# A modulation row between a head block's maximum and its combination, a new count of rows per slot, and the last vector turned earlier

### What does this kernel compute?

```python
ada = silu(c) @ w_ada + b_ada                       # (2048) @ (2048, 6*2048)
sh_m, sc_m, gt_m, sh_f, sc_f, gt_f = split(ada, 6)
h = rms_norm(x, g_pre_mix) * (1 + sc_m) + sh_m
y = token_mixer(h, ...)      # h @ w_in -> differential attention (8 heads) || gated linear attention -> @ w_out
x = x + gt_m * rms_norm(y, g_post_mix)
h = rms_norm(x, g_pre_ffn) * (1 + sc_f) + sh_f
y = hier_moe(h, ...)         # route to 2 of 32 experts: silu(h@w1) * (h@w3) @ w2
x = x + gt_f * rms_norm(y, g_post_ffn)
# one head block of the attention:
s = q @ k.T / 8 + bias;  p = softmax(s);  o = (p[0] - lam * p[1]) @ v
```

### Which lines change?

A row of `w_ada` (the last of its slot) now stands between a head block's maximum and its combination, which becomes an item of its own (`soft`); the other rows of the slot stand ahead of the head block, as all of them did. The counts of rows change: 57 rows instead of 50 lie in the 28 slots, 34 instead of 28 of them in slots 4 to 19, where the head blocks are; slots 8 and 16 hold none. `partial` of vector 2 moves from slot 10 to slot 8, that of vector 3 from slot 20 to slot 16, while `mod` of the two stands in slots 11 and 20. The `partial` of vector 5 moves from between the sums T2 and T4 to a place ahead of the first `prod`, and its `mod` from behind product 4 to behind product 3.

```diff
-ADA_IN = [1, 1, 1, 1, 2, 2, 2, 2, 2, 2, 0, 2, 2, 2, 2, 2, 2, 2, 2, 0, 3, 3, 3, 2, 1, 2, 2, 2, 4, 4, 3, 3]
+MOD_AFTER = {2: 7, 3: 16}
+ADA_IN = [1, 1, 1, 1, 3, 3, 3, 3, 0, 2, 2, 2, 3, 3, 2, 2, 0, 2, 2, 2, 3, 3, 3, 2, 2, 2, 2, 2, 2, 2, 2, 1]
@@ schedule()
         beside[last + 1].append(("partial", m))
-        beside[last + 2].append(("mod", m))
-    for n in range(64):
-        if ada_slot(n) < SLOTS:
-            beside[ada_slot(n)].append(("ada", n))
-    for j in range(ATT + 3):
-        beside[ATT_FROM + j].append(("att", j))
+        beside[max(last + 2, ATT_FROM + MOD_AFTER[m])].append(("mod", m))
+    for s in range(SLOTS):
+        here = [("ada", n) for n in range(64) if ada_slot(n) == s]
+        j = s - ATT_FROM
+        if 0 <= j < ATT:
+            here[-1:-1] = [("att", j)]
+            here.append(("soft", j))
+        elif 0 <= j < ATT + 3:
+            here.append(("att", j))
+        beside[s] += here
@@
+        if w == 3:
+            here += [("partial", 5)]
         out += here
     out += [("prod", 0), ("mix", "T1"), ("prod", 1), ("mix", "C11"), ("mix", "T3"), ("prod", 2),
-            ("mix", "T2"), ("partial", 5), ("prod", 3), ("mix", "T4"), ("prod", 4), ("mod", 5), ("mix", "U2"), ("prod", 5), ("prod", 6)]
+            ("mix", "T2"), ("prod", 3), ("mod", 5), ("mix", "T4"), ("prod", 4), ("mix", "U2"), ("prod", 5), ("prod", 6)]
@@ vector: the head block's second half, unchanged in itself, is now the item "soft"
-                        dve.wait_ge(p_exp, i + 1)
-                        if i:
-                            dve.wait_ge(pdT_ps, i)
-                        ...
+                elif kind == "soft":
+                    i = item[1]
+                    nk = P * (head_block(i)[1] + 1)
+                    dve.wait_ge(p_exp, i + 1)
+                    if i:
+                        dve.wait_ge(pdT_ps, i)
+                    link(V.reciprocal(st[:, 13:14], st[:, 11:12]))
+                    link(V.scalar_tensor_tensor(out=st[:, 14:15], ...))
+                    V.scalar_tensor_tensor(out=pd[:, 0:nk], ...).then_inc(pd_sb, 1)
```

More of the change, by code:

```diff
@@ L1445, in _ @@
                         V.tensor_reduce(st[:, 8:10], sc[:, :, 0:nk], axis=AX.X, op=ALU.max, negate=True).then_inc(p_max, 1)
-                        dve.wait_ge(p_exp, i + 1)
-                        if i:
-                            dve.wait_ge(pdT_ps, i)
[L1450 to L1453, removed]
+                elif kind == "soft":
[5 more added lines that the diff above has]
+                    link(V.reciprocal(st[:, 13:14], st[:, 11:12]))
+                    link(V.scalar_tensor_tensor(out=st[:, 14:15], in0=st[:, 13:14], scalar=lamv[:, 5:6], in1=st[:, L0(i):L0(i) + 1], op0=ALU.mult, op1=ALU.mult))
+                    V.scalar_tensor_tensor(out=pd[:, 0:nk], in0=pr[:, 1, 0:nk], scalar=st[:, 14:15], in1=pr[:, 0, 0:nk],
+                                           op0=ALU.mult, op1=ALU.add).then_inc(pd_sb, 1)
                 elif kind == "kv":
```

### What does the profiler show before the change?

The page is one execution under the profiler, slowest core; times in us unless marked ns, Lnnn a source line. Parts: engine busy times, 40 slices in busy tenths (PEclk is TensorE's granted clock), DMA queues, the critical chain, the costliest instruction groups (busy, mean ns, idle before and its releaser), DMA issues.

```text
span 1451.5 us, 18871 instructions
## 1 busy us (share of the span) xinstructions
PE 1215.2 (84%) x7389; PEld 558.7 (38%) x7390; DVE 770.1 (53%) x1094; ACT 210.5 (15%) x489; POOL 57.4 (4%) x76
## 2 busy tenths in 40 slices
PE   4899999999999989867676777776766679999977
PEld 3578775744444443322222222222222223333322
DVE  5777387887887765522343233323432345555525
ACT  3010131223111041100000000000100011111102
POOL 1000300111100020000000000000000000000020
PEclk9999999999999999987998888888888899999989
DMA  9999979799999799999999999999999999999995
GB/s 355 388 390 378 320 286 405 304 401 374 403 410 372 309 394 427 430 432 430 432 430 433 433 430 433 431 433 431 430 432 433 433 430 433 431 433 432 429 428 242
DMA packets 81652, 583.50 MB, mean 402 GB/s; under 512 B 5376, under 2 KB 30256, under 8 KB 56912
## 3 DMA queue, kind: packets, MB, share of 16 engines
q1 hardware_dynamic: 74256, 564.41, 94.0%
q10 hardware_dynamic: 5808, 14.85, 2.7%
q0 software_dynamic: 1552, 3.75, 0.9%
HBM read 579.30 MB, written 3.69 MB: 402 GB/s over the span
## 4 chain that ended last, share of the span: by engine, by line
DMA 42%; PE 33%; issue 2%; DVE 1%; ACT 0%; POOL 0%; SPq 0%; ACTq 0%; DVEq 0%
DMA stream<-in_w 42%; PE ps L1050 9%; PE ps L818 4%; PE ps L1106 4%; PE ps L951 3%; PE ps L1006 2%; PE ps L1057 2%; PE ps L909 2%; PE ps L1000 2%; PE ps L914 1%; PE ps L918 1%; PE ps L1012 0%; PE ps L1124 0%; PE ps L876 0%; PE ps L886 0%
## 5 line engine op out<-in xcount | busy, mean ns | idle before, releaser
L1050 PE MATMUL ps<-stream,wk 128*32 128x512 f32 x2304 | 327.0, 705 | 186.0 <-DMA stream<-in_w 185.2
L1573 DVE TENSOR_TENSOR acc<-ps,acc 128x2048 f32<-128x2048 f32 x37 | 84.8, 2291 | 382.2 <-PE ps L1006 382.2
L1050 PEld LDWEIGHTS ps<-stream,wk 128*32 128x32 f32 x2304 | 74.3, 125 | 422.4 <-issue 341.2
L818 PE MATMUL ps<-stream 128*128 128x512 f32 x320 | 141.0, 594 | 0.0
L1106 PE MATMUL ps<-stream,cst 128*32 128x512 f32 x1152 | 131.5, 595 | 9.7 <-DMA stream<-in_w 9.7
L711 PE MATMUL ps<-stream 128*128 128x256 f32 x512 | 113.9, 381 | 6.3 <-DVE stream L1179 2.3
L711 PEld LDWEIGHTS ps<-stream 128*128 128x128 f32 x512 | 97.2, 191 | 26.4 <-issue 8.2
L1057 PEld LDWEIGHTS ps<-cst,wk 128*128 128x128 f32 x576 | 74.0, 201 | 66.4 <-issue 66.4
L1006 PE MATMUL ps<-wk,cst 32*128 32x512 f32 x592 | 89.8, 678 | 0.8 <-ACT wk L1913 0.8
L1196 DVE SCALAR_TENSOR_TENSOR wk<-stream,cc,wk 128x768 f32<-128x768 f32 (+1 forms) x90 | 83.5, 928 | 11.2 <-DMA stream<-in_w_ada 8.6
L818 PEld LDWEIGHTS ps<-stream 128*128 128x128 f32 x320 | 59.4, 190 | 68.6 <-issue 68.5
(11 more groups left out here) (291 smaller groups left out, 1161.7 us busy)
## 6 DMA issues: line engine op xcount, KB each, us to landing
stream<-in_w SPq DMA_DIRECT2D x87, 4096.0 KB, 42.1
stream<-in_w_ada SPq DMA_DIRECT2D x64, 1024.0 KB, 8.2
stream<-in_w SPq DMA_DIRECT2D x16, 2048.0 KB, 11.9
stream<-in_w_in SPq DMA_DIRECT2D x7, 4096.0 KB, 16.1
stream<-in_w_ada SPq DMA_DIRECT2D x64, 384.0 KB, 9.9
stream<-in_w_ada SPq DMA_DIRECT2D x16, 512.0 KB, 10.1
stream<-in_w_in SPq DMA_DIRECT2D x4, 2048.0 KB, 13.4
stream<-in_w_out SPq DMA_DIRECT2D x2, 4096.0 KB, 16.6
```

The costliest lines, as they stand in the source:

```text
L818: last = nc.tensor.matmul(bank(fill % 2), hT[:, k, P * half:P * half + P], w[:, k, :], start=(k == 0), stop=(k == KD - 1))
L1050: last = nc.tensor.matmul(bank(1 + m)[32 * g:32 * g + 32, :], xe[:, k + g, :], w13[m][:, k + g, :], start=(k == 0), stop=(k == KD - 4))
L1573: V.tensor_tensor(y4, ps[:, b0:b0 + 4, :], y4, ALU.add).then_inc(ysum_sb, 1)
```

### How long did it take before?

| | us |
|---|---|
| median of 3 runs | 1453.21 (1452.81 to 1454.11) |
| the profiled execution, its own time | 1453.37 |
| its span in the trace | 1451.5 |
| TensorE (PE) busy | 1215.2 |
| VectorE (DVE) busy | 770.1 |
| ScalarE (ACT) busy | 210.5 |

### Did it help?

Run time went up by 1.9%.

The changed kernel takes 1480.18 us (median, 1478.84 to 1483.3) against 1453.04 us before: 27.1 us more, ratio 1.0188 with a 95% interval of 1.0175 to 1.0201. The span of the profiled execution is 1479.1 us for 1451.5 us.

The account below looks back on a forecast made before the run. TensorE sets the pace up to 517 us, the expert weights' DMA from 592 us. About 7 us of lateness, perhaps a microsecond more, and as much off for vanished waits: 1453.2 + 6.5 = 1459.7 us, range 1454.0 to 1464.0.

Parts of the forecast that it names:

- the first stall: Slot 6: head block 1, combined behind rows 8 and 9 at 240.7 us, makes TensorE stall about 3.9 us.
- A further 3 us up to head block 4: Slots 6 to 8: VectorE, at 8.8 us a slot, has block 4 at 267.7 us; TensorE then about 7 us late.
- Slots 12 and 13 may add a microsecond: Slots 12 and 13, later in the head-block slots: a possible further delay of about a microsecond.
- Below a microsecond elsewhere: Other places: waits of below a microsecond vanish, taking off as much as slots 12 and 13 may add.
- No slack to give the delay back: TensorE up to 517 us: nothing there has slack to return the delay of about 7 us.
- Nothing from hiding the exponential: Head blocks: VectorE's 0.94 us wait for each exponential is hidden, but TensorE did not wait for it; counted as nothing.
- nothing from turning vector 5 early: T4 is freed some 3.5 us earlier, its load gains about 1 us, which the next gate swallows.

### Why was the prediction wrong?

The forecast was 1459.7 us, in a range up to 1464; measured were 1480.2 us. The direction was right, and so was the mechanism of the first stall; the sum was not, as the forecast priced only one of the places where that mechanism works.

**The main cause** is the new count of rows per slot: with the old counts and everything else of the change kept, the kernel took 1451.3 us and TensorE's waits in the slots were gone. Row 8 of `w_ada` (counted from 0), the first behind a 4 MB unit in the queue, came when it had come before: it landed at 234.55 us, and at 234.35 us in the kernel before. But with three rows a slot it belongs to slot 5, with two it belonged to slot 6. So VectorE waits for it (6.6 us), and TensorE waits for the head block that stands behind it. The same happened at the next unit but one: row 26, the first behind it, belongs to slot 13, where such a row belonged to slot 14. The order alone is not the cause. The new counts in the old order were not run; an estimate speaks against a gain there: in the kernel before, two rows and a head block behind them took 7.4 us, so that block 1 would be combined at about 241.9 us, and it was combined at 240.7 us.

A count of bytes points at the same slots, but does not give the loss. Slots 4 to 7, with 12 rows of 1.05 MB and a unit of 4.2 MB, ask for 16.8 MB in the 30.8 us that the kernel before needed for them, 546 GB/s (an estimate that counts a row in the slot where it is added), where the DMA moved some 420; with 8 rows it was 409 GB/s. With half of each row loaded they ask for 341 GB/s, less than before the change, and TensorE was still 12.6 us late at the output products.

- *The first stall, 3.9 us in slot 6:* the forecast let row 8 land at 234.3 us and TensorE take head block 1 at 240.7 us. Measured: 234.55 and 240.7 us; TensorE began slot 7 4.0 us late. Right, but for one clause: the row does not land then whatever VectorE does, as with half of VectorE's work on each row it landed at 232.84 us.
- *A further 3 us up to head block 4, from VectorE's three rows a slot:* TensorE took that block 6.3 us late, near the 7 us forecast, and VectorE's pace was right: 8.5 us for a slot of three rows (forecast 8.8), block 4 combined at 267.05 us (267.7). What filled TensorE's time was another thing. Behind the stall the clock was granted at 0.53, and the product of slot 7 took 9.36 us for 7.03, so that TensorE came to blocks 2 to 4 no earlier than VectorE had them. With products of no use filling the waits, the product took 7.03 us again, TensorE waited 1.8 us for these blocks instead, and block 4 was taken only 0.5 us earlier. The forecast had no term for the clock. In three places its slow products show 5.6 us together; filling the waits there gave 4.3 us back (1475.9 us).
- *"Slots 12 and 13 may add a microsecond":* this is the step that failed most: the forecast did not put the first case's question to the second unit. Ten rows and a unit stand in slots 12 to 15 (14.7 MB in 32.5 us, an estimate of 452 GB/s). VectorE waited 6.5 us for row 26, TensorE lost 7.7 us in slot 14 and 2.2 us more to the clock: 9.9 us for 1.
- *Nothing for the slots behind the head blocks:* the forecast did not look at slots 20 to 27. There the products of the linear attention stand behind rows on VectorE; two waits of TensorE and the clock cost 9.8 us. With seven rows put back behind the output units the kernel took 1471.0 us and these waits were gone; with half of each row loaded they were gone too, so they hang on the bytes. They are not a matter of these slots alone, which ask for 429 GB/s where they asked for 413 (an estimate as above, 19 rows for 18 and two units). Ahead of them slot 19 now holds two rows, where it held none. The next unit went out at 366.8 us, 4.8 us after slot 19's product, where before it went out as that product ended (344.5 us), and the DMA moved 252 GB/s in slots 18 to 20 for 345. That the rows in slot 19 held the unit back, and that the later rows were late for it, is argued from these figures; no run isolated it.
- *Below a microsecond elsewhere:* one unforeseen wait of 2.4 us in slot 10, for the first four head outputs, adds 2.3 us (the last section says what lengthened it); the 0.9 us that vanish in slot 18 were counted.
- *No slack to give the delay back:* right. The products were 27.4 us late at the output projection, and the end 27.6 us.
- *Nothing from hiding the exponential, nothing from turning vector 5 early:* nearly right. With the old counts the two together gave 0.13% (0.02 to 0.24%).

The sum of the places is 6.3 (slots 6 and 7) + 2.3 (slot 10) + 9.9 (slots 14 and 15) - 0.9 + 9.8 (slots 24 to the first output unit) = 27.4 us. The forecast had the first and, as waits of below a microsecond that vanish, the fourth; of the other three, 22.0 us, it had at most one.

That a row stood behind a unit in one queue decided who waited: with the units issued by another engine VectorE waited at most 0.9 us for a row, but TensorE waited 31 us for units, and the kernel took 1492.7 us. VectorE's time has its share: with half of its work on each row TensorE was 14.1 us late at the output products, with half of the bytes 12.6 us. How the lateness would divide with both at once was not tried.

### What carries over to other kernels?

When small loads share a queue with large ones, ask of every large load in which stage the first small load behind it is needed, before and after the change. Here that small load landed about 18 us after the large one was issued (17.9 and 17.7 us in two places of the changed kernel, 17.9 us for the first of them before the change); three rows a slot for two needed it one slot earlier. The loss came at each such place and not only at the first that was found. The bytes of a stage, with all else that its queue carries, divided by the stage's time, show where to look, but not how much is lost: 546 and 452 GB/s asked of some 420 cost 6.3 and 9.9 us. With the large loads issued by another engine only the place of the lateness changed: TensorE waited 31 us for them. And a wait of TensorE can cost more than its length: the product behind it may run at the lower clock, here 2.3, 2.2 and 1.1 us behind waits of 3.5, 6.7 and 5.5 us.

### What did the runs show of the hardware?

- Filling a wait with products of no use was worth its cost here: 18 of them, some 0.9 us each, made the kernel 4.3 us faster, and the granted clock stayed at 1.00 behind the first filled wait, where it had been 0.53.
- Waits of about the same length do not always cost the clock: behind a wait of 2.4 us in slot 10 the next 32 products took 7.07 us in the changed kernel and in the one with half of each row loaded, but 8.76 us in two others with the same wait (with the products of no use, and with seven rows moved back).
- Small operations of GpSimd can last about 2 us longer when they begin while VectorE adds a row, which has two inputs in SBUF. In the changed kernel's timeline of GpSimd the power of four numbers takes 3.04 us inside a row (VectorE's ran from 273.80 to 276.15 us) and 1.11 us in another place, where it began 0.1 us ahead of the row:

```profile
274.02 3.04 POOL L2019 TENSOR_TENSOR st<-st,cst 128x4 f32<-128x4 f32 x1
...
316.52 1.11 POOL L2019 TENSOR_TENSOR st<-st,cst 128x4 f32<-128x4 f32 x1
```

This sits on the way of the head outputs and is most of the 2.4 us that TensorE waits for them in slot 10 (in the kernel before, the same operation in the same place took 1.05 us). The Trainium skill, "SBUF — State Buffer", section "Who interferes with whom", states that a VectorE instruction with two SBUF inputs contends with a GpSimd instruction that reads SBUF, and that the lock on the ports the two share is exclusive. The trace agrees in size (2.0 us more than before the change, of a row of 2.35 us). With half of VectorE's work on each row (1.28 us for a row) the operation took 1.05 us and TensorE's wait fell to 0.6 us, but that run moved other times too; spans of GpSimd are rough, and no run isolated it. Nor is it so each time: behind an operation lengthened in this way (2.16 us at 293.47 us), the next one began at 295.73 us, while VectorE was adding the next row, and took 0.23 us.
